# Moving copies, memsets and one tile around the S5 matrices in a hybrid recurrent layer

## The edit

The 16 copies from `U5` to `U4` move from VectorE to ScalarE, behind its evacuation of the S5 projection, and signal `u4_made`. The memsets of `GY`, `C0` and `BB` move to the head of VectorE's program, where it waits for the statistics of the norm. TensorE computes HGRN tiles 0 and 1 ahead of turning `BB`, where it computed tile 0 alone, and tiles 2 and 3 behind it. The waits follow: the load of `wglu`, which lands on part of `U5`, waits for `u4_made`; the wait for the tables is split in halves.

```diff
@@ -490,7 +490,8 @@
             weights(index[("hg", 0)])
             weights(index[("hg", 1)])
 
-            sp.wait_ge(sem("s5_set"), 4)
+            sp.wait_ge(sem("s5_set"), 2)
+            sp.wait_ge(sem("u4_made"), 16)
             sp.dma_start(wglu, I["s5_w_glu"].rearrange("(k p) c -> p k c", p=P)).then_inc(sem("s5_in"), 16)
             weights(index[("rkv", 0)])
 
@@ -783,7 +784,7 @@
                     else:
                         gemm(wslot(i, 0, 8, 512), P * q, 8, h, "z_ev")
 
-            hg_tiles(0, 0)
+            hg_tiles(0, 0, 1)
             pe.wait_ge(sem("s5_set"), 2)
             for q in range(4):
                 b = 6 + q % 2
@@ -805,7 +806,7 @@
                 take(6 + misc[0] % 2)
                 return 6 + misc[0] % 2
 
-            hg_tiles(0, 1, 2, 3)
+            hg_tiles(0, 2, 3)
             pe.wait_ge(sem("s5_set"), 3)
             for a in range(2):
                 b = ring[0] % 6
@@ -821,7 +822,7 @@
                 m.then_inc(sem("bc_turned"), 1)
                 give("bc_ev", b)
             pe.wait_ge(sem("bc_ev"), 4)
-            pe.wait_ge(sem("s5_set"), 4)
+            pe.wait_ge(sem("u4_made"), 16)
             for j in range(NJ):
                 for ri in range(2):
                     b = misc_bank()
@@ -1551,6 +1552,10 @@
             act.wait_ge(sem("x_kept"), 1)
             for t in range(2):
                 z_evac(compact(U5[:, t, :]), ACT.Copy, base + G * t)
+            act.wait_ge(sem("z_ev"), 2 * G)
+            for p_ in range(DS):
+                for q in range(4):
+                    copy(U4[32 * p_:32 * p_ + 32, q::4, :], U5[32 * q:32 * q + 32, :, DS - 1 - p_::DS]).then_inc(sem("u4_made"), 1)
             def window(dst):
                 def go(g, bank, fn):
                     yield nc.scalar.activation(dst[:, OC], bank[:, 0:NO], fn)
@@ -1872,8 +1877,12 @@
                 step(tt(d, d, GSC[:, n, k0:k1, 1:].unsqueeze(3).to_broadcast([P, k1 - k0, NS, LS]), MUL))
                 step(tt(d, d, MOD[:, 24 * n + k0:24 * n + k1, 1:].unsqueeze(3).to_broadcast([P, k1 - k0, NS, LS]), ADD), name)
 
-            step(v.memset(eps[:], RMS_EPS))
-            root(1)
+            step(v.memset(eps[:], RMS_EPS), "var_ready")
+            step(v.memset(GY[:].rearrange("p a b c d -> p (a b c d)"), 0.0))
+            step(v.memset(C0.rearrange("p a b c -> p (a b c)"), 0.0))
+            dve.wait_ge(sem("cs_ready"), 1)
+            step(v.memset(BB[:].rearrange("p a b c d -> p (a b c d)"), 0.0))
+            dve.wait_ge(sem("rs_ready"), 1)
             for k in range(KT):
                 dve.wait_ge(sem(f"x_in{k}"), 16)
                 step(tt(hT[:, k, :], xT[:, k, :], RS, MUL), "xn_ready")
@@ -1958,9 +1967,6 @@
             step(v.memset(flag[:], 0.0), "s5_set")
 
             flat3 = lambda x: x.rearrange("p a b c -> p (a b c)")
-            step(v.memset(BB[:].rearrange("p a b c d -> p (a b c d)"), 0.0))
-            step(v.memset(GY[:].rearrange("p a b c d -> p (a b c d)"), 0.0))
-            step(v.memset(flat3(C0), 0.0))
             dve.wait_ge(sem("s5_in"), 32)
             zr = V(12).unsqueeze(2).to_broadcast([P, NJ, 16])
             zi = V(13).unsqueeze(2).to_broadcast([P, NJ, 16])
@@ -2006,11 +2012,7 @@
                 step(v.tensor_scalar(C0[hp, 1, :, cols], CT[hp, 1], -1.0, None, MUL))
             step(v.memset(flag[:], 1.0), "s5_set")
 
-            dve.wait_ge(sem("z_ev"), 2 * G)
-            for p_ in range(DS):
-                for q in range(4):
-                    step(v.tensor_copy(U4[32 * p_:32 * p_ + 32, q::4, :], U5[32 * q:32 * q + 32, :, DS - 1 - p_::DS]))
-            step(v.memset(flag[:], 1.0), "s5_set")
+            dve.wait_ge(sem("u4_made"), 16)
             step(tt(I32, idS[:, 0:32], idS[:, 32:64], ADD))
             step(tt(dI[:], I32.unsqueeze(1).to_broadcast([P, NJ, 32]), par("s5_dd", 0, NJ).unsqueeze(2).to_broadcast([P, NJ, 32]), MUL))
             step(v.memset(flat3(FIR), 0.0))
@@ -2024,12 +2026,12 @@
                         step(v.tensor_copy(FIR[qp, js, o + 1:DS, :], kern[qp, :, 1:p_ + 1, :]))
                     step(tt(FIR[qp, js, o, :], kern[qp, :, 0, :], dI[qp, js, :], ADD), "bc_ev" if p_ == DS - 1 else "dve_step")
 
-            dve.wait_ge(sem("tab_ready"), 2)
             tab = lambda x, h: x[:, 4 * M * h:4 * M * (h + 1)]
             m3 = lambda x: x.rearrange("p (j m) -> p j m", j=4)
             for h in range(2):
                 js = slice(4 * h, 4 * h + 4)
                 tc, ts, mg = (tab(x, h) for x in (ctab, stab, mtab))
+                dve.wait_ge(sem("tab_ready"), h + 1)
                 dve.wait_ge(sem("e_ev"), 8 * (h + 1))
                 e0, e1 = (SS[:, ri, js, 1:M + 1] for ri in range(2))
                 for ri, e in enumerate((e0, e1)):
```

## The computation

```python
z = h @ w_in                       # h: modulated RMSNorm of x, (tokens, 1024)
u_a, p_b, q_c, f_c, i_c, og_c, gate_logits = split(z)
# S5: complex diagonal recurrence, input and output matrices per group
bbr = zr[..., None] * b_re - zi[..., None] * b_im
bbi = zr[..., None] * b_im + zi[..., None] * b_re
er = einsum('nlgc,gpc->nlgp', ug, bbr)
ei = einsum('nlgc,gpc->nlgp', ug, bbi)
sr, si = scan(s = a * s + e)       # complex, over the tokens
y = einsum('nlgp,gcp->nlgc', sr, c_re) - einsum('nlgp,gcp->nlgc', si, c_im)
y = gelu(y + d_skip * u); y = y * sigmoid(y @ w_glu + b_glu)
# HGRN2 branch: silu(q_c), sigmoid(f_c), i_c, sigmoid(og_c), chunked recurrence
# RWKV-7 branch, gates, output projection and ConvFFN follow
```

## Where the time went without the edit

| | before |
|---|---|
| time, median of 3 runs | 886.85 us (886.2 to 889.1) |
| profiled execution, its own time | 891.73 us |
| its span, slowest core (the cores: 875.7 to 889.9) | 889.9 us |
| TensorE matmul busy | 801.5 us (90%) |
| VectorE busy | 479.0 us (54%) |
| ScalarE busy | 247.6 us (28%) |
| GpSimd busy | 75.4 us (8%) |
| mean granted TensorE clock, slowest core | 0.907 |

### Profiler output for the unedited kernel

One profiled execution on the slowest core, in us unless ns is written; L12 is line 12 of the kernel. 1 busy time (PEld: TensorE's weight loads), 2 busy tenths in 40 slices (PEclk: granted clock), 3 DMA queues, 4 the chain that ended last, 5 costly groups with the idle time before them and its releaser, 6 DMA issues.

```text
span 889.9 us, 21934 instructions; the slowest of 8 cores (875.7 to 889.9 us)
## 1 busy us (share of the span) xinstructions
PE 801.5 (90%) x9588; PEld 614.1 (69%) x9588; DVE 479.0 (54%) x1098; ACT 247.6 (28%) x530; POOL 75.4 (8%) x217
## 2 busy tenths in 40 slices
PE   5598799989889879999999999996999797999996
PEld 3255566665447457765786568666998696999995
DVE  0448999963246854853685458556234235333335
ACT  3341003040233425500560046103320301322223
POOL 7004980000000000000000000000000000000000
PEclk9879788888779969989998999898999998999998
DMA  8951103022534360002000200022523399899900
GB/s 259 303 182 36 59 1 108 1 80 81 167 129 160 126 203 11 3 3 72 7 3 2 97 6 3 1 82 91 200 100 110 96 301 302 263 291 289 298 16 29
DMA packets 69551, 101.67 MB, mean 114 GB/s; under 512 B 2896, under 2 KB 41424, under 8 KB 69456
## 3 DMA queue, kind: packets, MB, share of 16 engines
q1 hardware_dynamic: 67008, 96.88, 34.8%
q10 hardware_dynamic: 2448, 3.39, 1.3%
HBM read 98.99 MB, written 1.27 MB: 113 GB/s over the span
## 4 chain that ended last, share of the span: by engine, by line
PE 73%; DVE 15%; DMA 6%; ACT 3%; issue 2%; SPq 0%; DVEq 0%; ACTq 0%
PE ps L662 72%; DMA W<-in_w_ada 4%; DVE arena L1854 3%; DVE arena L2261 1%; PE ps L666 1%; DVE mixer L1854 1%; DVE arena L1857 1%; DVE xo L1857 1%; DVE arena L2290 1%; DMA arena<-in_xT 1%; DMA W<-in_w_in 1%; DVE Y L1854 1%; ACT arena L1453 1%; DVE Y L2107 1%; DVE hT L1854 1%
## 5 line engine op out<-in xcount | busy, mean ns | idle before, releaser
L662 PE MATMUL ps<-hT,W 128*128 128x134 f32 (+2 forms) x1520 | 367.4, 393 | 8.6 <-ACT Y L1591 6.8
L662 PEld LDWEIGHTS ps<-hT,W 128*128 128x128 f32 x1520 | 242.6, 203 | 83.6 <-issue 10.8
L662 PEld LDWEIGHTS ps<-arena 64*64 64x64 f32 (+3 forms) x6088 | 179.3, 136 | 87.2 <-issue 49.0
L662 PE MATMUL ps<-arena 64*64 64x64 f32 (+6 forms) x6088 | 216.0, 230 | 18.9 <-DVE arena L2261 5.1
L1453 ACT ACTIVATE arena<-ps 128x512 f32<-128x512 f32 (+9 forms) x188 | 85.3, 480 | 246.0 <-PE ps L662 232.2
L662 PE MATMUL ps<-hT,arena 128*128 128x134 f32 x896 | 107.8, 282 | 4.6 <-DVE hT L2412 4.6
L662 PEld LDWEIGHTS ps<-hT,arena 128*128 128x128 f32 x896 | 106.5, 194 | 5.0 <-issue 4.0
L1857 DVE SCALAR_TENSOR_TENSOR arena<-arena,PAR 128x134 f32<-128x134 f32 x88 | 31.5, 358 | 76.8 <-ACT arena L1821 74.4
L1854 DVE TENSOR_TENSOR arena<-arena 128x200 f32<-128x200 f32 (+13 forms) x84 | 43.2, 515 | 41.8 <-PE ps L662 38.4
L637 POOL COPY arena<-arena 128x4 f32<-128x4 f32 x22 | 4.1, 187 | 592.6 <-DMA arena<-in_conv_state 592.6
L662 PE MATMUL ps<-W,arena 128*32 128x512 f32 x192 | 32.3, 806 | 15.8 <-DMA W<-in_w_ada 15.8
(11 more groups left out here) (238 smaller groups left out, 676.2 us busy)
## 6 DMA issues: line engine op xcount, KB each, us to landing
W<-in_w_ada SPq DMA_DIRECT2D x12, 2048.0 KB, 10.3
W<-in_w_in SPq DMA_DIRECT2D x8, 2048.0 KB, 8.7
arena<-in_w_up SPq DMA_DIRECT2D x16, 1024.0 KB, 10.9
arena<-in_w_down SPq DMA_DIRECT2D x8, 1024.0 KB, 7.2
W<-in_w_in SPq DMA_DIRECT2D x13, 512.0 KB, 7.6
W<-in_w_up SPq DMA_DIRECT2D x6, 1024.0 KB, 10.5
arena<-in_w_out SPq DMA_DIRECT2D x2, 2048.0 KB, 12.5
W<-in_w_down SPq DMA_DIRECT2D x3, 1024.0 KB, 7.0
```

The costliest lines, as they stand in the source:

```text
L662: return nc.tensor.matmul(out, lhsT, rhs, start=start, stop=stop, skip_group_check=True)
```

## Forecast, written ahead of the run

TensorE was taken as the limit except for its 8.78 us wait. Memsets 5.2 us plus tile 2.0 us gave 7.2 us, with about 1 us from the clock, part possibly given back: 879.2 us, range 875.5 to 883.8.

## On the chip

The kernel now needs 1.4% less time.

| | before | after |
|---|---|---|
| time, median of 20 runs each | 887.71 us | 881.08 us |
| ratio after / before, 95% interval | | 0.9861 (0.9820 to 0.9902) |
| profiled execution, its own time | 891.73 us | 890.08 us |
| its spans by core | 875.7 to 889.9 us | 855.7 to 888.4 us |
| mean granted clock by core | 0.907 to 0.922 | 0.904 to 0.948 |

A forecast was written before the change was run, and what follows sets the result against it.

The forecast's parts named there:

- The pause shrinks by 7.2 us (5.2 for the memsets, 2.0 for the tile done inside it), and 1.5 us stays: At TensorE's 8.78 us wait for the S5 input matrices: moved memsets save 5.2 us, the second HGRN tile fills 2.0 us.
- The clock adds about 1 us: While the matrices are turned, granted clock 0.51 before: with 1.5 us of idle it may stay high, worth about 1 us.
- The feared case: Later stages: busier TensorE throttled longer, all gain lost, about 888 us; chances given only for outcomes, same 0.08, slower 0.03.
- the fear that 0.81 comes earlier: After the gap: a TensorE that rests less may be granted 0.81 earlier, giving back part of the gain; no size given.
- The price set on it, 8 us for a point of mean clock: Later stages: one point of mean granted clock was taken as about 8 us of kernel time.
- The copies on ScalarE take about 10 us: ScalarE: 16 copies at 0.60 us each take about 10 us, ending near 95 us, long before TensorE needs them.
- The 7.2 us reach the end, as the scan shifts along: Behind the S5 products: the scan of the states shifts with them, so the 7.2 us should reach the kernel's end.

The follow-up runs named there:

- the first four experiments: Four variants of the changed kernel: a pause from four loads (907.48 us), copies back on VectorE (0.9971), memsets back (0.9997), first RWKV weights loaded later (885.21 us).
- the kernel with loads in the pause: The changed kernel with TensorE held for four small loads in a row before turning the input matrices; 907.48 us beside 894.27 us for the kernel before.

## Afterwards

### Why the prediction was wrong

**The main cause of the outcome.** The kernel got 1.4% faster, 12.3 us (0.7%, 6.6 us, by the plain medians), because the wait of all cores for the S5 input matrices, 8.8 us, is gone, and with it, on most cores, a fall of the granted clock that followed this pause. Before, all eight cores came back to full clock behind the pause, fell to 0.81 about 5 us later and stayed near there until 266 us. After, six of eight cores in the profile were never held at 0.81, and 51 of 80 core pairs over 20 runs kept a mean clock of 0.93 or more (called high below), against 12 of 104 in the kernel before. One wait more for TensorE in the changed kernel, with the same work, made a pause of 7.2 us on every core: all eight fell again, and no pair of 16 stayed high. The three memsets moved alone, in the kernel before, gave a pause of 1.3 us, no fall in any of eight cores in this stage, and 12 of 16 pairs high. With the memsets put back alone into the changed kernel, the ratio to the kernel before was 0.9997: of the three parts, the memsets carry the gain.

**Predicted: 879.2 us, 0.9% less than before, range 875.5 to 883.8; measured ratio 0.9861, that is 874.5 us on 886.85.** The plain median of after is 881.08 us. The direction was right and the size by the ratio too small, and the mechanism of the clock was missed. Step by step:

- *The pause shrinks by 7.2 us (5.2 for the memsets, 2.0 for the tile done inside it), and 1.5 us stays.* The wait of 8.8 us vanished whole. The memsets took 7.5 us off the time at which the matrices are ready, not 5.2, because the products behind them then met smaller GpSimd operations (5.72 us for eight of them, against 7.69 us).
- *The clock adds about 1 us.* This is the step that failed: what went beyond the removed wait is about 4.5 us (below). Only the half clock right behind the pause was priced, by the stretch of turning at 0.51. The 0.81 of the next 160 us was read as a given of the kernel and not as something the pause had brought. On a core that keeps 1.00, tiles 2 and 3 take 27.93 us against 33.02 us at 0.81, and the next 96 matmuls of this kind, behind the S5 products, 27.92 against 34.04 us. The feared case, that a TensorE with less rest is held at 0.81 for longer, was the wrong way round for six cores. On cores 2 and 3 the fear that 0.81 comes earlier came true, at 95 instead of about 105 us, but it also ended about 10 us earlier. The price set on it, 8 us for a point of mean clock, was high: in after, pairs 2.7 points apart in clock (0.919 and 0.945) were 14.1 us apart in span, about 5 us a point.
- *The copies on ScalarE take about 10 us.* They took 18.53 us, and TensorE did not wait for them, since they end at 102.8 us and are needed at about 127 us. On VectorE they delay the scan: with them put back alone, TensorE waited 13.4 us for the second scan, against 7.7 us, and high cores took 865.4 us against 861.1.
- *The 7.2 us reach the end, as the scan shifts along.* Two things took some back. The first RWKV weight load, freed from waiting for the copies, now starts when the tiles end, and TensorE pauses 4.66 us where it had paused 0.86 us. With that load held back alone, the pause was 1.16 us. And at full clock TensorE outruns VectorE's two scans and waits 7.7 us for the second; behind this wait core 0 was at half clock for about 10 us.

**How the parts add up.** The time is that of the slowest core. In 19 of 20 runs of after at least one pair had a mean clock below 0.93, and a core of such a pair set the time, so the high cores, on average 861.1 us, set it in one run, the fastest, 867.16 us. Cores in pairs between 0.90 and 0.93 averaged 875.2 us in after, at a mean clock of 0.919, and 883.0 us, at 0.913, in the 19 runs of the kernel before that were made beside the first four experiments: 7.8 us less, about the removed wait with the half clock behind it. The rest of the 12.3 us, about 4.5 us, is argued and not isolated: with one or two low pairs in most runs, where before there were three or four, the worst of the low cores is less bad. By the plain medians, 6.6 us apart, there would be no such rest.

**What stays open.** How the pause brings the fall about is not known. A longer pause, of 10.6 to 13.1 us, brought only two of eight cores down. A limit on what the cores draw when they return together would be one reading, but the spread does not bear it out: the turning began on the eight cores within 5.5 us of each other there, and within 4.5 us with the wait of 7.2 us, where all eight fell. And a joint return alone is not enough: at 57 to 60 us of the kernel before all eight cores came from half clock to 1.00 and then multiplied without a gap until 84 us, and none fell. What differs is, among other things, that GpSimd rested until 79 us, and behind the later pause TensorE, VectorE and GpSimd were all busy nearly without rest. But with the copies back on VectorE all three were as busy without a pause, at 1.00, and behind the longer pause six cores stayed at 1.00 with all three busy. So neither the pause nor the load nor the joint return alone decides, and no experiment varied them one by one. Why a pair falls without a pause, as cores 2 and 3 did at 95 us, is not known either.

### What to carry to other kernels

A wait that all cores of a chip share can cost more than its length: look at the granted clock of each core for the 100 us and more behind it, and compare cores, before taking a low clock for a constant of the kernel. Where a wait is removed, ask which transfer it also held back, and what that will now collide with; here a weight load that is used some 50 us later lengthened a pause from 1.16 to 4.66 us. And work that is cheap to move to an engine's own idle time, such as three memsets, may be worth more than its duration, because what follows it moves away from another engine's heavy stretch.

### What the runs showed of the hardware

- The granted clock knows a state of 0.81 beside 1.00 and 0.50. It came and went by pairs of cores: 2 and 3 alone in after, 0 and 1 alone in the kernel with loads in the pause. With the copies back on VectorE, cores 0 and 1 fell at 228 us, in a later stage, and left 0.81 by 392 us. Its windows, core 0:

```profile
229.00:246.00 17.00, 15.23 (x194) 8.86 (x194) 4.28 (x15) 5.29 (x15) 0.00 (x0) 0.81 0.54 163
330.00:388.00 58.00, 57.17 (x876) 45.24 (x876) 32.27 (x56) 24.64 (x42) 0.00 (x0) 0.81 0.01 2
392.00:440.00 48.00, 46.04 (x696) 30.49 (x694) 25.93 (x73) 12.66 (x27) 0.00 (x0) 1.00 0.14 37
```

  So the state lasted about 160 us, as in the kernel before (103 to 266 us).
- VectorE's 16 strided copies took 16.55 us in the kernel before, the last of them with GpSimd idle, and 23.06 us some 20 us earlier, all beside GpSimd's operations on 128x1024 elements. Its eight products for the input matrices took 7.69 us in the kernel before and 5.72 us when they came over 5 us earlier, beside smaller operations of GpSimd.
